# A head loop dealt anew: 30 product items with each group of heads, one maximum for both score halves, evictions and roundings moved in their engines' order

**Profile.** One profiled execution on the slowest core, in us unless ns is written; L12 is line 12 of the kernel. 1 busy time (PEld: TensorE's weight loads), 2 busy tenths in 40 slices (PEclk: granted clock), 3 DMA queues, 4 the chain that ended last, 5 costly groups with the idle time before them and its releaser, 6 DMA issues. The chain is left out here.

```text
span 1249.4 us, 13971 instructions
## 1 busy us (share of the span) xinstructions
PE 1089.6 (87%) x5475; PEld 772.9 (62%) x5475; DVE 513.9 (41%) x871; ACT 412.3 (33%) x813; POOL 100.6 (8%) x106
## 2 busy tenths in 40 slices
PE   4999999989999999999998898899982988777764
PEld 2766687777877777778877676787762333222221
DVE  4511125647344454452445756455465111110116
ACT  4431222112245555552236565423230111111113
POOL 0000011111000000000000101000022111111001
PEclk9999999989999999999999999899995999999996
DMA  8856522211321212223221112671555789999956
GB/s 302 278 193 245 203 68 68 69 42 34 111 70 64 77 60 85 77 75 132 81 93 39 37 41 60 270 293 56 214 214 204 320 336 422 422 420 421 420 226 241
DMA packets 70446, 221.23 MB, mean 177 GB/s; under 512 B 9362, under 2 KB 19915, under 8 KB 56179
## 3 DMA queue, kind: packets, MB, share of 16 engines
q1 hardware_dynamic: 65490, 208.87, 44.8%
q0 software_dynamic: 4608, 10.49, 2.2%
q10 hardware_dynamic: 288, 1.05, 0.2%
HBM read 205.68 MB, written 21.00 MB: 181 GB/s over the span
## 5 line engine op out<-in xcount | busy, mean ns | idle before, releaser
L1048 PE MATMUL ps<-w_high,h_high 128*128 128x512 f32 x600 | 242.5, 404 | 3.3 <-DVE arena L1881 2.6
L1048 PE MATMUL ps<-w_high,h_low 128*128 128x512 f32 x600 | 235.5, 393 | 0.0
L1048 PE MATMUL ps<-w_low,h_high 128*128 128x512 f32 x600 | 235.2, 392 | 0.0
L1786 DVE TENSOR_TENSOR w_low<-w_loaded,w_high 128x2048 fp32r<-128x2048 f32 x44 | 100.8, 2290 | 177.6 <-ACT w_high L1434 177.6
L1282 PE MATMUL ps<-arena 128*64 128x512 f32 x512 | 121.0, 627 | 25.1 <-DMA arena<-in_moe_w_up 17.7
L1048 PEld LDWEIGHTS ps<-w_high,h_high 128*128 128x128 f32 x600 | 113.9, 190 | 38.7 <-issue 13.1
L1048 PEld LDWEIGHTS ps<-w_high,h_low 128*128 128x128 f32 x600 | 113.6, 189 | 24.8
L1048 PEld LDWEIGHTS ps<-w_low,h_high 128*128 128x128 f32 x600 | 113.8, 190 | 22.4
L1434 ACT CAST w_high<-w_loaded 128x2048 fp32r<-128x2048 f32 x44 | 84.0, 1909 | 75.4 <-DMA w_loaded<-in_w_in 41.5
L1282 PEld LDWEIGHTS ps<-arena 128*64 128x64 f32 x512 | 40.4, 145 | 103.6 <-issue 103.6
L1542 ACT COPY arena<-ps 128x512 f32<-128x512 f32 x55 | 32.2, 586 | 175.5 <-PE ps L1048 175.4
(11 more groups left out here) (291 smaller groups left out, 1611.0 us busy)
## 6 DMA issues: line engine op xcount, KB each, us to landing
w_loaded<-in_w_in SPq DMA_DIRECT2D x32, 1024.0 KB, 5.6
arena<-in_moe_w_gate SPq DMA_DIRECT2D x32, 1024.0 KB, 13.0
arena<-in_moe_w_up SPq DMA_DIRECT2D x32, 1024.0 KB, 19.5
arena<-in_moe_w_down SPq DMA_DIRECT2D x32, 1024.0 KB, 21.0
arena<-in_w_ada SPq DMA_DIRECT2D x24, 1024.0 KB, 5.7
gates<-arena SPq DMA_DIRECT2D x20, 256.0 KB, 2.0
arena<-y_rows SPq DMA_DIRECT2D x10, 512.0 KB, 8.0
arena<-in_x_sample SPq DMA_DIRECT2D x8, 512.0 KB, 8.4
```

The costliest lines, as they stand in the source:

```text
L1048: mm = pe.matmul(out, x[:, t, kk * P:(kk + 1) * P], w[w_buf(i)][:, k, :], start=(begins and k == 0 and j == 0), stop=(k == HK - 1 and j == ...
L1786: dve.tensor_tensor(w_lo[b][:], w_raw[b], w_hi[b][:].bitcast(F32), ALU.subtract).then_inc(w_split, 1)
```

**Old kernel.**

| | before |
|---|---|
| median of 3 runs | 1249.58 us (1248.02 to 1250.05) |
| profiled execution: time / span | 1251.25 us / 1249.4 us |
| mean granted TensorE clock | 0.958 of full speed |
| TensorE busy | 1089.6 us, 87% of the span |
| VectorE busy | 513.9 us, 41% |
| ScalarE busy | 412.3 us, 33% |

**Reference program.**

```python
rq, rk, rv, rg, dq, dk, dv, gr, gd = jnp.split(h @ w_in, IN_SPLITS, axis=-1)
...
def diff_attention(q, k, v, lam):          # 8 heads, two score halves (c) for each
    s = jnp.einsum('bqhcd,bkhcd->bchqk', qblk, k).astype(F32) * scale
    p = jax.nn.softmax(s, axis=-1)
    a = p[:, 0] - lam * p[:, 1]
    return jnp.einsum('bhqk,bkhe->bqhe', a, vf)
...
ret_out = (jax.nn.silu(rg.astype(F32)) * o_r).astype(h.dtype) @ w_ret_o
...
merged = jax.nn.sigmoid(gr) * ret_out + jax.nn.sigmoid(gd) * diff_out
return merged @ w_o, dk, dv, s_f, s_b
```

**Change tried.** Section gd1 moves from the first run of the head loop to the second, so each has 30 items; it is placed behind dv1 in the order of weights, its sums get a tile of their own, and the splitting of the retention output follows it. In a step the weight roundings (cv) of the previous step's share stand between the copy of the transposes and the exponents. The eviction of a step's last item, where it is a second half, is held back ("late") to behind the next step's maxima, and a gate's tanh that would follow it moves ahead of the exponents. VectorE's work of a step is cut in two entries of the plan, S and E. Both maxima come from one instruction.

```diff
-        gate_sum = od[:, :, N512:D]
+        gate_sum = tiles(198, NT, N512)
...
-        SECTIONS = ["rq", "rk", "rv0", "rv1", "dq0", "dk0", "dv0", "rg0", "rg1", "gr0", "gr1", "gd0", "gd1", "dq1", "dk1", "dv1",
+        SECTIONS = ["rq", "rk", "rv0", "rv1", "dq0", "dk0", "dv0", "rg0", "rg1", "gr0", "gr1", "gd0", "dq1", "dk1", "dv1", "gd1",
...
                 share[max(k - 1, 0) * len(mine) // products].append(item)
+            rounds, late = [], []
             for j, s in enumerate(mine):
                 h, t = steps[s]
                 plan.append(("S", s))
+                plan.extend(late)
                 if j:
                     plan.append(("AT", s - 1))
+                for item in rounds:
+                    emit(item)
                 plan.append(("E", s))
+                rounds = [item for item in share[j] if item[0] == "cv"]
+                late = []
+                after = []
                 for item in share[j]:
-                    emit(item)
+                    if item == ("mm", "wr0", 0, 0) or after:
+                        after.append(item)
+                    elif item[0] == "mm":
+                        emit(item)
+                        held = j + 1 < len(mine) and item == [x for x in share[j] if x[0] == "mm"][-1]
+                        if held and item[3] == 1:
+                            late.append(("late", len(dense) - 1))
+                    elif item[0] != "cv":
+                        if late:
+                            rounds.insert(len(rounds) - sum(x[0] == "cv" for x in rounds), item)
+                        else:
+                            emit(item)
                 if t in (1, 2, 3) and h in extra:
                     prep(*extra[h][t - 1])
                 if j:
                     plan.append(("PV", s - 1))
                     if t == 0:
                         plan.append(("H", h - 1))
+                for item in after:
+                    emit(item)
+            for item in late + rounds:
+                emit(item)
             plan.append(("AT", mine[-1]))
             plan.append(("PV", mine[-1]))
             plan.append(("H", 4 * half + 3))
 
-        attention(0, [x for s in ("gr0", "gr1", "gd0", "gd1") for x in gate_section(s)])
+        attention(0, [x for s in ("gr0", "gr1", "gd0") for x in gate_section(s)])
         for item in section("dq1") + section("dk1", ropes("dq1")) + section("dv1", ropes("dk1")):
             emit(item)
 
-        for t in range(2):
-            emit(("split", "o", t, 0))
-        first = []
+        first = gate_section("gd1") + [("split", "o", t, 0) for t in range(2)]
...
+        late_evicted = {e[1] for e in plan if e[0] == "late"}
...
                     gate_out(*e[1:])
+                    if spill_at[e[1:]] == len(spill_at) - 1:
+                        for x in st_gate:
+                            sp.wait_ge(x, 16 * len(spill_at) // 2)
+                        for v in range(2):
+                            load_gate(v)
...
+                if what == "o" and t == 0 and half == 0:
+                    act.wait_ge(pe_dense, last_of["gd1"] + 1)
...
+                    if e[1] not in late_evicted:
+                        dense_item(e[1])
+                elif e[0] == "late":
                     dense_item(e[1])
...
-                    dve.tensor_reduce(mx[:, 0:1], score[0][:, 0:n], AXX, ALU.max)
-                    link(dve.tensor_reduce(mx[:, 1:2], score[1][:, 0:n], AXX, ALU.max))
+                    link(dve.tensor_reduce(mx[:], psf[:, 2 * N512:6 * N512].rearrange("p (c n) -> p c n", c=2)[:, :, 0:n], AXX, ALU.max))
                     dve.tensor_scalar(neg_mx[:, s % 2, :], mx[:], -DH ** -0.5, None, ALU.mult).then_inc(max_ready, 1)
+                elif e[0] == "E":
+                    s = e[1]
+                    h, t = steps[s]
                     dve.wait_ge(exp_done, 2 * s + 2)
```

More of the change, by code:

```diff
@@ L339, in emit @@
         def emit(item):
-            if item[0] in ("cv", "split", "gate", "rope"):
+            if item[0] in ("cv", "split", "gate", "rope", "late"):
                 plan.append(item)
@@ L840, in _ @@
                         load_gate(wr_items.index(n) + 2)
[L841 to L846, removed]
+                    if n == last_of["wr1"]:
                         sp.wait_ge(pe_dense, n + 1)
```

**Forecast.** TensorE was taken to bound both runs of the head loop, with only its waits to give back. The sum was 1249.6 - 13 + 4, so 1240.6 us; the forecast was 1240.5 us, range 1230 to 1248.

**Outcome.** New time over old: 1.0064, so slower.

The changed kernel is slower: median 1255.91 us (1255.51 to 1258.07, 5 runs) beside 1248.12 us (1247.16 to 1250.05, 5 runs) of the kernel before, a ratio of 1.0064 with a 95% interval of 1.0048 to 1.008. It is 7.8 us slower than the kernel before, where 9 us less were forecast, and 15.4 us above the forecast of 1240.5 us.

A forecast was written before the change was run, and what follows sets the result against it.

The forecast's parts named there:

- 13 us of waits on two lines: Head loop: TensorE's waits on the head output's scale-and-square line and on the exponents fall, taking 13 us off the kernel.
- 11 us of TensorE's waits on the line that scales and squares the head output: Head loop, both runs: some 11 of 14.1 us go, as roundings move before the exponents and maxima go first.
- A second term: Product items after held evictions: wait at most some 1.8 us, about three steps a half, 4 us in all.
- The waits on the exponents: Head loop: 2 us of TensorE's waits on the exponents go; they were put at 5.2 us in the second run.
- The gates' tanhs ahead of the exponents: ScalarE in the head loop: gate tanhs now precede the exponents and wait for the held eviction too.
- the rival by which tanhs and held evictions delay the exponents at nearly every step: Head loop: 0.6 us in each of 40 steps, 24 us against 13, ending at 1260.6 us; slower given 0.07.
- TensorE bounds the loop: Both runs of the head loop: TensorE is busy nearly all the time and can give back only its waits.
- dealing 30 and 30 items in place of 40 and 20: Head loop: the second run hides its chain better, the first worse; the two were taken as even.
- One instruction for both maxima: VectorE in a head-loop step: the merged maximum saves perhaps 0.1 us a step, mostly off the path.

**Why the prediction was wrong.**

**The main cause: evictions held back past the next step's maxima.** The kernel became 7.8 us slower (ratio 1.0064). With the holds left out beside preparation transposes it took 1251.72 us (1.0013), and with none at all 1251.31 us (1.0013); put on the kernel that has only the new deal (30 product items in each run), which by itself runs at 0.9999, the holds made it 1268.61 us (1.0126), with the tanhs that follow them moved behind the exponents. Taking away only the holds beside preparation transposes brought 6.4 of the 7.8 us back. The product items and the preparation transposes share two accumulation banks in turn. Where a transpose follows the held item, the next item comes to the held item's bank after 2.4 us of scores and transposes, and finds the maxima (1.76 us) under way and the eviction (0.69 us) behind them: TensorE stood for 1.86 us in each of four steps, 7.4 us in all. The page "Perfetto Trace Analysis" of the Trainium skill, under "Optimizing Tensor Performance", says that independent matmul groups should rotate through different banks so that one's evacuation overlaps the next one's matmuls; the trace agrees, since the four stops are exactly where the eviction came a turn of the rotation too late.

**The step that failed: 13 us of waits on two lines were taken for 13 us of the kernel's time.** The prediction let 11 us of TensorE's waits on the line that scales and squares the head output go, and 2 us of those on the exponents, and beside the held banks put nothing for waits that the new order would bring elsewhere. With no eviction held back, so without the cost that it set against this gain, the kernel took 1251.31 us (1.0013; 0.9996 to 1.003): nothing of the 13 us came. The waits that went came back in others: from the start of the loop to the end of its second run TensorE's waits add up to 24.8 us in the kernel before and 25.9 us in that one. This is by far the larger part of the miss of 15.4 us.

**A second term was too small.** The prediction named the wait for a held bank, counted about three steps a half at up to 1.8 us, and put 4 us on them, as if most were hidden. The wait was 1.86 us as said, but 7.4 us in all, and without it the kernel took 6.4 us less. Three steps a half have a held eviction beside a preparation transpose; one of them costs nothing, since the next step is a context tile with short scores and maxima (the maxima took 0.42 us there), and of the other two nothing was hidden. In the four stops no matmul ran: the rest of the step comes behind the product in TensorE's order and waited with it.

**Half clock was left out of the sum.** The granted clock fell to 0.50, TensorE's level of 1.2 GHz, in three stretches from the start of the loop to the end of its second run in the changed kernel, 13.6 us together, where the kernel before had two with 6.8 us. Over the whole execution there was no more of it (mean granted clock 0.958 in both): ahead of the loop there was less (0.99 in place of 0.98), but that stage took no less time for it (379.8 and 379.0 us). Before and after:

```profile
648.30:651.70 3.40, 3.40 (x12) 2.24 (x9) 1.99 (x3) 0.20 (x1) 0.00 (x0) 0.50 0.67 257
781.40:784.80 3.40, 3.40 (x10) 2.63 (x9) 1.40 (x7) 1.41 (x6) 0.00 (x0) 0.50 0.00 0
```

```profile
477.90:481.30 3.40, 3.40 (x10) 2.62 (x9) 3.33 (x4) 2.20 (x5) 0.00 (x0) 0.50 0.11 40
542.80:549.50 6.70, 5.12 (x13) 3.99 (x14) 1.30 (x1) 3.85 (x9) 2.63 (x3) 0.50 0.65 228
744.20:747.50 3.30, 3.30 (x10) 2.42 (x9) 1.40 (x3) 0.09 (x1) 0.00 (x0) 0.50 0.29 87
```

Matmuls of 512 columns then start 0.43 us apart and not 0.23. The stretches at 478 and 744 us come 1.4 and 1.1 us after the end of a stop of 1.86 us, the one at 543 us begins inside the stop of 4.23 us. TensorE was busy for 11.8 us of these stretches and for 6.8 us of those of the kernel before, so they cost an estimated 2.5 us more. That the stops brought them on is argued from this order in time, not shown. The page "TensorE: Matmul & The Clock Gate" of the Trainium skill, under "HAM oscillation — how this bites in real kernels", tells of waits between groups of matmuls that send the array back to half rate, so that each group starts cold; the trace agrees in part: two of the four stops of 1.86 us were followed by half clock, two were not.

**The gain was there, and was given back in new waits.** Of the 14.1 us for which TensorE waited for the square of the head output, 11 us were to go. That line has 8.0 us now, of which 4.2 us is one stop at the end of the first run; everywhere else 3.8 us are left, so 10.3 us did go (3 us of them by the new deal alone). The stop at the end was not foreseen: in the last step the roundings of the weights come ahead of the mix on VectorE, the eviction of the last item comes behind them, and a gate's tanh on ScalarE waits for it with the square behind it. The waits on the exponents, of which 2 us should have gone, were 5.2 us and are 4.8 us over both runs. And where gd1 now meets wr0 in the second run, TensorE stood 2.9 us for the split of the retention output, which had its place ahead of the loop before. The gates' tanhs ahead of the exponents, named as a risk, cost little: the exponents' waits are 4.8 us over both runs with the holds and 5.5 us without any. So the rival by which tanhs and held evictions delay the exponents at nearly every step, 1260.6 us in a sum that left out the 4 us for the held banks, came nearer in number than the forecast, but its mechanism did not appear.

**What held.** That TensorE bounds the loop, and that dealing 30 and 30 items in place of 40 and 20 comes out even: alone it ran at 0.9999 (0.9981 to 1.0017). One instruction for both maxima saved little, as said: 1.79 us from its start to the next instruction's, against 1.86 us for the two (698.62 to 700.48 us of the kernel before).

**The account.** All of TensorE's waits from the start of the loop to the end of its second run add up to 24.8 us before and 29.3 us after. New are 7.4 us for held evictions, 4.2 us at the end of the first run and 2.9 us for the split; gone are 10.3 us of waits on the square; smaller ones make the rest of the 4.5 us. With the 2.5 us for the clock that gives 7.0 of the 7.6 us by which the loop grew (410.0 to 417.6 us).

**What stays open.** Moving the weight roundings ahead of the exponents, and taking both maxima at once, are in the kernel without holds (1.0013) and not in the kernel with the deal alone (0.9999), and the intervals overlap: their net worth is not told from nothing, and neither was tried by itself. That the holds cost 15.9 us on the kernel with the deal alone and gave 6.4 us back when taken from the changed kernel fits the longer stops and the half clock there; the tanhs stand behind the exponents there too, which was not tried apart. Without a hold the square's waits outside the last step stay short, but the stop of the last step (3.7 us) remains. An edit meant to shorten that stop left the ratio at 1.0063, since it took 0.9 us off and moved the rest. A kernel with this stop really gone was not tried.

**What to carry to other kernels.**

Before an eviction is moved behind something else on its engine, ask which matmul needs that bank next, count the turns of the rotation by the list of all its users (transposes too), and price the whole delay, not the part that seems exposed: in all four stops of 1.86 us the matmuls behind the waiting one stood too. A wait that goes on one line is a gain only if the sum over all lines falls, and the ends of a loop, where there is no next step to fill, have to be read by themselves. In a kernel like this one, allow beside new stops of 1.9 to 2.8 us for a clock that may fall behind them: it cost up to about as much as the stops (an estimated 8.8 us beside 9.4 us), and in the changed kernel far less (2.5 us beside 7.4 us).

**What was not expected of the hardware.**

Half clock followed some short stops and not others of the same length: of the four of 1.86 us in the changed kernel, the two that ended at 476.45 and 743.03 us were followed within 1.5 us by 3.4 us at half clock, and the other two by none. In the kernel before, one stretch (781.4 us) came behind stops of only 1.46 and 1.02 us. Nor is it the same from kernel to kernel: with the last step of each run reordered, which left the four stops as they were, half clock in the loop was 23.8 us in place of 13.6 us, in an execution of 1261.24 us. With the holds on the new deal, 9.4 us of stops went with 17 us more of half clock, an estimated 8.8 us of cost. Ten runs of one kernel spread over 7 us (1247.02 to 1254.27 us with nothing held back) at mean granted clocks of 0.956 to 0.961.
